# Delta rule of a hybrid encoder layer: turnings of the packed levels as products with the identity, and keys times state moved into the fifth level

### Which function is being tuned?

```python
    lower = jnp.where(strict, jnp.einsum('bhncd,bhnsd->bhncs', k_beta, k) * decay, 0.0)
    ...
    sol = lax.linalg.triangular_solve(eye + lower, rhs, left_side=True, lower=True, unit_diagonal=True)
    ...
    def step(state, xs):
        u_i, w_i, qd_i, kt_i, a_i, d_i = xs
        v_new = u_i - jnp.einsum('bhcd,bhde->bhce', w_i, state)
        o_i = jnp.einsum('bhcd,bhde->bhce', qd_i, state) + jnp.einsum('bhcs,bhse->bhce', a_i, v_new)
        state = state * d_i[..., None, None] + jnp.einsum('bhcd,bhce->bhde', kt_i, v_new)
        return state, o_i
```

### Which lines change?

The turnings of levels 3 to 5 are no longer transposes, first of f and then of b, but products of T_late with the identity, head by head with the two directions by turns, each into its own 64 rows of bank c. T_late of b is 64 wide instead of 128, and its zeros go. Keys times state is done at level 5 between the turnings and the packed product instead of after level 6; VectorE's subtraction from the values follows the updates of T of level 5, ahead of the lower product of the next chunk. The first product of level 6 waits for both subtractions, since it writes the same bank.

```diff
@@ -823,7 +823,7 @@
 
         M = [sb(f"M_T_{d}", [P, LEVELS, H, P]) for d in ("f", "b")]
         Y, Y_last = big("Y"), big("Y_last")
-        T_late = [sb(f"T_late_{d}", [P, H, width]) for d, width in (("f", P // 2), ("b", P))]
+        T_late = [sb(f"T_late_{d}", [P, H, P // 2]) for d in ("f", "b")]
         late_ready, passed = ct("late_ready", PACKED), sem("c_passed")
         o_sb = sb("o_chunk", [P, 2, 2, H, P])
         loaded = both(lambda d: Event(top, f"c_loaded_{d}", 64))
@@ -954,7 +954,7 @@
                         if packed(n):
                             for d in range(2):
                                 act.wait_ge(*t_ready[d].now(t, n - 1))
-                                act.activation(T_late[d][:, :, OWN[d]].rearrange("p h (m b) -> p h m b", b=1 << n), T_blocks(T[d][j][:, :, :], n, 1 - d), ACT.Copy).then_inc(late_ready[d].sem, 1)
+                                act.activation(T_late[d][:, :, :].rearrange("p h (m b) -> p h m b", b=1 << n), T_blocks(T[d][j][:, :, :], n, 1 - d), ACT.Copy).then_inc(late_ready[d].sem, 1)
                         for d in range(2):
                             act.wait_ge(*y_pe[d].now(t, n))
                             if n == LEVELS - 1:
@@ -986,8 +986,6 @@
                 own = Chain(dve, own_dve, 2 * 2 * (H + 3 * (H - 1)))
                 for d in range(2):
                     dve.memset(S[d][:, :, :], 0.0)
-                    if d:
-                        dve.memset(T_late[d][:, :, OWN[1 - d]], 0.0)
                     ins = dve.memset(M[d][:, :, :, :], 0.0)
                 ins.then_inc(cleared, 1)
 
@@ -1053,11 +1051,13 @@
                                     x, change = blocks(T[d][j][:, :, :], n, d), blocks(banks[d][1][:, :, :], n, d)
                                 dve.tensor_tensor(x, x, change, ALU.subtract).then_inc(t_ready[d].sem, 1)
                             else:
-                                dve.wait_ge(*known_pe[d].now(t))
-                                dve.tensor_tensor(rest[d][:, :, :], v_tok[:, j, d], banks[d][0][:, :, :], ALU.subtract).then_inc(rest_ready[d].sem, 1)
                                 dve.wait_ge(*umu_pe[d].now(t))
                                 half = lambda x: x[EARLY[d], :, LATE[d]]
                                 dve.tensor_tensor(half(U[d]), half(U[d]), half(banks[d][2]), ALU.subtract).then_inc(u_last[d].sem, 1)
+                        if n == LEVELS - 2:
+                            for d in range(2):
+                                dve.wait_ge(*known_pe[d].now(t))
+                                dve.tensor_tensor(rest[d][:, :, :], v_tok[:, j, d], banks[d][0][:, :, :], ALU.subtract).then_inc(rest_ready[d].sem, 1)
                         if not last:
                             if n in (1, 2):
                                 differences(*nxt, n - 1)
@@ -1134,8 +1134,11 @@
                             if h == H - 1:
                                 ins.then_inc(y_pe[d].sem, 1)
 
-                def m_t_last(j):
-
+                def m_t_last(t, j):
+
+                    for d in range(2):
+                        pe.wait_ge(*rest_ready[d].now(t))
+                    pe.sem_inc(passed, 1)
                     for h in range(H):
                         for d in range(2):
                             e, l = EARLY[d], LATE[d]
@@ -1145,14 +1148,28 @@
 
                 def t_turned(t, j, n, d):
 
-                    pe.wait_ge(*(late_ready[d].now(t, n - FIRST_PACKED + 1) if packed(n) else t_ready[d].now(t, n - 1)))
+                    pe.wait_ge(*t_ready[d].now(t, n - 1))
                     if n > 2:
                         pe.wait_ge(*u_copied[d].now(t, n - 2))
-                    if packed(n):
-                        pe.sem_inc(passed, 1)
-                        each_head(lambda h: pe.transpose(C[d][0:OWN[d].stop, h, :], T_late[d][:, h, :], ident[:, :])).then_inc(u_pe[d].sem, 1)
-                    else:
-                        each_head(lambda h: pe.transpose(C[d][:, h, :], T[d][j][:, h, :], ident[:, :])).then_inc(u_pe[d].sem, 1)
+                    each_head(lambda h: pe.transpose(C[d][:, h, :], T[d][j][:, h, :], ident[:, :])).then_inc(u_pe[d].sem, 1)
+
+                def t_turned_packed(t, n):
+
+                    for d in range(2):
+                        pe.wait_ge(*u_copied[d].now(t, n - 2))
+                        pe.wait_ge(*late_ready[d].now(t, n - FIRST_PACKED + 1))
+                    pe.sem_inc(passed, 1)
+                    for h in range(H):
+                        for d in range(2):
+                            ins = mm(C[d][OWN[d], h, :], T_late[d][:, h, :], ident[:, :], start=True, stop=True)
+                            if h == H - 1:
+                                ins.then_inc(u_pe[d].sem, 1)
+
+                def keys_state(t, j):
+                    for d in range(2):
+                        pe.wait_ge(*grown[d].now(t))
+                        pe.wait_ge(*y_copied[d].now(t, LEVELS - 2))
+                        each_head(lambda h: mm(A[d][:, h, :], kg[d][j][:, h, :], S[d][:, h, :], start=True, stop=True)).then_inc(known_pe[d].sem, 1)
 
                 def t_m_t(t, n, d):
                     pe.wait_ge(*y_copied[d].now(t, n))
@@ -1170,9 +1187,11 @@
                             if h == H - 1:
                                 ins.then_inc(tmt_pe[d].sem, 1)
 
-                def t_m_t_turned():
-
-
+                def t_m_t_turned(t):
+                    for d in range(2):
+                        pe.wait_ge(*y_copied[d].now(t))
+                        pe.wait_ge(*u_copied[d].now(t))
+                    pe.sem_inc(passed, 1)
                     for h in range(H):
                         for d in range(2):
                             e, l = EARLY[d], LATE[d]
@@ -1187,6 +1206,7 @@
 
                         if packed(n):
                             m_t_packed(t, j, n)
+                            t_turned_packed(t, n)
                         for d in range(2):
                             if n < LEVELS - 1:
                                 if not packed(n):
@@ -1195,10 +1215,12 @@
                                 pe.wait_ge(*masks[d].now(t, n + 2))
                             if n == 2:
                                 pe.wait_ge(*state_ready[d].last(i, j))
-                            if n > 1:
+                            if n > 1 and not packed(n):
                                 t_turned(t, j, n, d)
+                        if n == LEVELS - 2:
+                            keys_state(t, j)
                         if n == LEVELS - 1:
-                            m_t_last(j)
+                            m_t_last(t, j)
                         elif packed(n):
                             t_m_t_packed(t, n)
                         else:
@@ -1211,12 +1233,7 @@
                                 keys_keys(*nxt, n - 3)
                             if n in (5, 6):
                                 keys_queries(*nxt, n - 5)
-                    for d in range(2):
-                        pe.wait_ge(*grown[d].now(t))
-                        pe.wait_ge(*y_copied[d].now(t))
-                        pe.wait_ge(*u_copied[d].now(t))
-                        each_head(lambda h: mm(A[d][:, h, :], kg[d][j][:, h, :], S[d][:, h, :], start=True, stop=True)).then_inc(known_pe[d].sem, 1)
-                    t_m_t_turned()
+                    t_m_t_turned(t)
                     for d in range(2):
                         pe.wait_ge(*u_last[d].now(t))
                         pe.wait_ge(*rest_ready[d].now(t))
```

### What did one profiled run look like?

How to read it: one execution, slowest core, us unless ns; L and a number is a source line. 1 busy time by engine, 2 the same in 40 slices (tenths; PEclk the granted TensorE clock), 3 DMA queues, 4 the chain that set the end, 5 groups by cost and what they waited for, 6 DMA issues and landing times. The chain is left out here.

```text
span 3412.0 us, 51271 instructions
## 1 busy us (share of the span) xinstructions
PE 2974.9 (87%) x16920; PEld 2416.2 (71%) x16920; DVE 2369.2 (69%) x2857; ACT 1915.8 (56%) x2444; POOL 539.2 (16%) x582
## 2 busy tenths in 40 slices
PE   7996999578888886999999998999099999999990
PEld 5774887468887785677777775787078888888870
DVE  4554655455555554888888886554379998999977
ACT  4443454234344443788878877222078887888862
POOL 0110000065555550000000000000411101111103
PEclk9998999789999997999999999999599999999995
DMA  4324122221221113000000001544377799977947
GB/s 147 110 104 145 50 71 93 63 80 62 65 88 62 61 62 106 16 13 19 15 18 18 18 6 49 190 175 147 106 272 252 269 352 397 364 249 290 363 179 308
DMA packets 278484, 465.38 MB, mean 136 GB/s; under 512 B 57205, under 2 KB 131957, under 8 KB 277386
## 3 DMA queue, kind: packets, MB, share of 16 engines
q1 hardware_dynamic: 252186, 378.91, 32.1%
q0 software_dynamic: 19456, 60.87, 5.0%
q10 hardware_dynamic: 6768, 24.64, 1.8%
HBM read 357.40 MB, written 107.00 MB: 136 GB/s over the span
## 5 line engine op out<-in xcount | busy, mean ns | idle before, releaser
L1539 DVE TENSOR_TENSOR probs_rest<-probs,probs_first 128x1024 fp32r<-128x1024 f32 x256 | 313.4, 1224 | 83.8 <-ACT probs_first L1595 82.8
L1589 ACT ACTIVATE probs<-scores_by_key 128x1024 f32<-128x1024 f32 x256 | 262.9, 1027 | 139.8 <-PE scores_by_key L1440 139.7
L1525 DVE TENSOR_REDUCE row_max<-scores_by_query 128x1 f32<-128x1024 f32 x251 | 306.2, 1220 | 24.4 <-PE scores_by_query L1452 23.3
L1595 ACT ACTIVATE probs_first<-probs 128x1024 fp32r<-128x1024 f32 x256 | 271.5, 1060 | 8.2
L2316 DVE TENSOR_TENSOR w_piece_rest<-w_up_slots,w_piece_first 128x2048 fp32r<-128x2048 f32 x94 | 215.5, 2293 | 53.6 <-ACT w_piece_first L2237 53.6
L2237 ACT ACTIVATE w_piece_first<-w_gate_slots 128x2048 fp32r x94 | 180.9, 1924 | 125.3 <-issue 73.0
L2316 DVE TENSOR_TENSOR w_piece_rest<-w_down_slots,w_piece_first 128x2048 fp32r<-128x2048 f32 x94 | 215.1, 2289 | 19.9 <-ACT w_piece_first L2237 18.3
L2316 DVE TENSOR_TENSOR w_piece_rest<-w_gate_slots,w_piece_first 128x2048 fp32r<-128x2048 f32 x94 | 215.5, 2292 | 18.1 <-ACT w_piece_first L2237 15.5
L1462 PE MATMUL pv<-probs_first,v_first 128*65 128x512 f32 x512 | 205.6, 402 | 0.7 <-DVE probs_rest L1539 0.7
L2057 POOL DMA_INDIRECT scratch_slot_token<-token_ids,dest x32 | 32.3, 1010 | 1095.5 <-DVE dest L1998 1082.6
L1464 PE MATMUL pv<-probs_rest,v_first 128*65 128x512 f32 x512 | 202.2, 395 | 0.0
(11 more groups left out here) (464 smaller groups left out, 8100.8 us busy)
## 6 DMA issues: line engine op xcount, KB each, us to landing
w_gate_slots<-in_w_gate SPq DMA_DIRECT2D x32, 2048.0 KB, 12.9
w_up_slots<-in_w_up SPq DMA_DIRECT2D x32, 2048.0 KB, 15.8
w_down_slots<-in_w_down SPq DMA_DIRECT2D x32, 2048.0 KB, 9.7
scratch_y<-y_block ACTq DMA_DIRECT2D x47, 512.0 KB, 6.4
scratch_y<-zeros_g SPq DMA_DIRECT2D x17, 512.0 KB, 4.9
x_in<-in_x SPq DMA_DIRECT2D x16, 512.0 KB, 4.0
scratch_xT<-xT_tile POOLq DMA_DIRECT2D x16, 512.0 KB, 4.5
scratch_feat<-features SPq DMA_DIRECT2D x8, 1024.0 KB, 4.2
```

The lines of the kernel that those rows point to most:

```text
L1525: dve.tensor_reduce(peak[:, un.g, x // 2, x % 2:x % 2 + 1], flat(sweep_place(x % room)[:, :, :]), AX.X, ALU.max).then_inc(peaked.sem, 1)
L1539: dve.tensor_tensor(at_slot(p_rest), at_slot(prob), at_slot(p_first).bitcast(F32), ALU.subtract).then_inc(rest_ready.sem, 1)
L1589: act.activation(pair_of(prob[:, s % P_RING, :, :]), pair_of(st[:, s % S_RING, :, :]), ACT.Exp, scale=SCALE).then_inc(exped.sem, 1)
L1595: act.activation(pair_of(p_first[:, s % P_RING, :, :]), pair_of(prob[:, s % P_RING, :, :]), ACT.Copy).then_inc(first_ready.sem, 1)
```

### How fast was the old version?

| | us |
|---|---|
| median of 3 runs | 3414.82 (3414.48 to 3419.74) |
| profiled execution, its own time | 3413.58 |
| span of the profile | 3412.0 |
| TensorE matmuls busy | 2974.9 (87%) |
| VectorE busy | 2369.2 (69%) |
| ScalarE busy | 1915.8 (56%) |
| GpSimd busy | 539.2 (16%) |

### What happened to the run time?

Slower: a run takes 1.8% more time than it did.

The kernel became slower: 3478.32 us (3473.32 to 3480.65), beside 3414.65 us for the kernel before in the same comparison, a ratio of 1.0184, with a 95% interval of 1.0165 to 1.0202.

The account below looks back on a forecast made before the run. The prediction took the stage as bound by one chain through TensorE, ScalarE and VectorE, level by level, TensorE often waiting. Terms summed to +0.4 us a chunk, about +6 us, plus about +9 us for held U_f: 3430 us, range 3405 to 3452.

Parts of the forecast that it names:

- U_f's copy starts about 0.35 us later: Turnings at two packed levels: ScalarE's U_f copy starts 0.35 us later, Y_b and U_b queue behind; +0.7 us a chunk.
- The sum: All terms of turnings, fifth level, sixth level and chunk end together: +0.4 us a chunk, about +6 us.
- the fifth level at +0.7 us: Fifth level: keys times state stands between copies and packed product; with the turning's delay, +0.7 us.
- the two blocks that leave: Sixth level: two blocks leave the path ahead of the last product, -1.8 us.
- the end of the chunk: Sixth level down to the output products: -1.8 us, +1.3 us for subtractions, VectorE free sooner; -1.0 us counted.
- three delays of the turnings: Packed levels: later turnings, +0.7 us a chunk for two levels, the third inside the fifth level's +0.7 us.
- VectorE's held U_f, "+9 us more": GpSimd's masks end 1.3 us later; if VectorE's U_f is held, updates slip up to 1.2 us in some chunks.
- The strongest way to the other side: Turnings overlap better, U_f's delay vanishes, sixth level's gain stays: about -0.5 us a chunk, 3407 us.

### Why was the prediction wrong?

It forecast slower, which held, but 3430 us with a range up to 3452, and 3478.32 us came. The main cause of the loss is that the turning of f ends 0.4 us later at the packed levels and TensorE's clock falls with it: the kernel before with its own transposes merely in the other order, b ahead of f, lost 71.9 us (3488.85 beside 3416.93 us), its TensorE waiting 1.66 us instead of 1.16 ahead of each packed product and its clock granted at 0.90 instead of 0.98. A second, smaller cause is the length of the loop's code, 12 to 20 us.

- **"U_f's copy starts about 0.35 us later".** Right: ScalarE waited 0.58 us for it at a third level instead of 0.21, as the products by turns end together where the transposes of f ended first.
- **The sum took every level at the full clock.** This is the step that failed. It added up delays of 0.35 us as if a longer wait cost only its own length, and put nothing for the clock. In the 14 chunks between the first and the last, the granted clock was 0.93 of 2.4 GHz after the change and 0.98 before. Not granted were so 0.07 x 602.81 = 42 us and 0.02 x 540.23 = 11 us: the clock costs up to 31 us more, twice the loss that was forecast. In one packed product of the changed kernel the same kind of pass goes from 0.27 to 0.42 us right after a wait of 1.62 us, and there the lower level of 1.2 GHz lasts through the next level as well. Products of no use, put into the wait of the kernel with the swapped transposes, brought its clock back from 0.90 to 0.94 and its loss from 71.9 to 49.8 us, though its copies stayed as late.
- **How near the edge the stage stood.** Waits of 1.16 and 1.19 us a packed level went with a clock of 0.98 and 0.99 (the kernel before, and the one with only keys times state moved), waits of 1.64 and 1.66 us at all three levels with 0.90. Between them it is not the wait alone. With the useless products in it the wait was 1.17 us again and the clock only 0.94. The changed kernel with one product a head for both turnings (1.66 us) and the same with ScalarE copying Y_b ahead of U_f (1.39 us) both had 0.93: the second lost 20 us less (31.1 us over the kernel before instead of 51.4), because its chain is shorter, and nearly all of what it still lost is the clock. The profile before showed 0.98 for the stage, so a little of it was at half clock already; that was the sign that was passed over.
- **The code.** The prediction had no term for it. A product needs two passes where a transpose needs one, so TensorE's body of two chunks grew from 1505 to 1605 instructions, and it no longer stayed in place: 97 packets of code instead of 43, and two stops of 1.7 us on average in six passes, 20.0 us in all. Turning both directions with one product a head (1509 instructions) removed the fetches and left 51.4 us of loss where the change has 63.7; with ScalarE's copies reordered in both, 31.1 and 44.3. That would be 12 to 13 us net. It is on the low side, as the kernel with the single product is later at each level by 0.2 us of ScalarE's wait (39.8 and 31.2 us in 42 levels). And the second pair is weak: in its profiles the 14 chunks differ by 3.8 us only, with a clock of 0.95 with the fetches and 0.93 without. So the price of the fetches is known only as 12 to 20 us. In the Trainium skill, "Runtime: NRT & Kernel Launch", section "Instruction fetch mechanics", TensorE's instruction memory is a FIFO of 2048 instructions filled in blocks of 16 KiB, and a taken branch whose target isn't at hand waits for a fetch. The blocks and the place of the stops agree (16 KB a packet, stops of up to 2.1 us in the first two levels of a pass); the size does not bound it here, as a body of 1605 was fetched anew in every pass and one of 1577 in one pass of the profile.
- **Keys times state in the fifth level.** The prediction put the fifth level at +0.7 us, turning included, the two blocks that leave at -1.8 us, and the end of the chunk at -1.0 us in sum. With this move alone a chunk takes 37.74 us instead of 38.18 at full clock and the kernel 3407.76 us beside 3413.57; the prediction's terms without its three delays of the turnings give about -0.65 us a chunk, so the mechanism was right and the gain somewhat too large. What it didn't see: the move also fills TensorE's wait at the fifth level. With the turnings as products and the keys left at their old place, the kernel took 3508.78 us and its clock was 0.90, so beside the products the move is worth 30 us, not 6, and some 21 us of that are the clock (63 us not granted instead of 42).
- **VectorE's held U_f, "+9 us more".** This was the fear that VectorE's U_f, which takes 3.38 us in one chunk, would be held by GpSimd's later masks. It didn't come: the operation never took over 1.2 us in the changed kernel. The term was a guess from one row, and a rare one: the kernel before shows 3.4 us in three chunks of 16 and 1.3 us in twelve. Without it the forecast would have been 3421 us, further off; that the number came as near as it did is owed to a term for something that didn't happen.
- **The strongest way to the other side**, that the two directions' turnings overlap better and the delay vanishes, didn't occur: one pair of passes took 0.11 us, eight pairs 0.9 us, as the prediction had read from the pairs of 64 columns.

The terms, as an estimate for the 14 chunks: three levels of 0.37 us later at full clock and -0.44 us for the keys give 0.7 us a chunk, 10 us; the stops for code were 20.0 us; the clock is up to 31 us. Together they make 61 of the 62.6 us. That the sum closes does not part them exactly, as the clock's share is a most and the fetches' net price may be nearer to 12 us.

Two things stay open. What besides the wait ahead of the packed product brings the clock down isn't known: at 1.17 us it was 0.98 in one kernel and 0.94 in another. And how much of the changed kernel's own loss is the clock was not measured by a run of itself.

### What carries over to other kernels?

Where TensorE works in short bursts between waits, read the granted clock of that stage before summing up delays: if it is a little under 1, a wait that grows by 0.5 us a burst can cost several times its length (here 71.9 us for some 20 us of delay), and work moved into the wait, such as another step's products, can be worth more than its own time (30 us beside 6). When one engine copies results in a fixed order, finish first what it copies first; interleaving two streams of work ends both at the end. Count the instructions of a loop's body before and after an edit, passes of float32 products included, and look at the queue that carries code.

### What did the runs show of the hardware that was not expected?

- The order of two sets of transposes alone moved the kernel by 71.9 us, 2.1%, through the granted clock (0.98 to 0.90 in the stage).
- Whether the turnings were transposes or products made no difference to the clock at equal waits: 0.90 both with swapped transposes (1.66 us a wait) and with products (1.64 us). The kernel with the products had the fetches besides; with them and without them the clock was 0.93 in the changed kernel and the one with a single product a head.
- A wait of the same length went with different clocks: 1.16 us a level with 0.98 in the kernel before, 1.17 us with 0.94 where the turning of f was late and two useless products stood ahead of the wait.
- A semaphore increment on TensorE took 0.15 us; 12 of them hid in a wait, 16 did not, and the 0.36 us that they added to a level went with 66.2 us of loss, fetches included.
